# Moving the route tables five blocks later and spacing the gate groups closer in a PEER layer

## What was changed

Three constants change: N0 from 35 to 41, NROUTE from 31 to 36, NTURN from 32 to 37. The 64 groups stand 21/16 blocks apart from block 41 to block 123, where they stood 88/63 blocks apart from block 35 to block 123. The list FILL_AT, which counted steps of the routing and named those after which a fill came, is replaced by a number of fills given to each routing part: none in the subkey tops of the first half of the tokens, five in its `route`, two in each of the eight subkey tops of the second half, and fifteen in its `route`.

```diff
-N0 = 35
-NROUTE = 31
-NTURN = 32
-FILL_AT = (54, 55, 57, 66, 69, 72, 75, 78, 81, 84, 87, 90, 93, 96, 99, 102, 105, 107, 116, 119, 120, 121, 122,
-           123, 125, 126, 127, 128, 129, 130, 131,)
+N0 = 41
+NROUTE = 36
+NTURN = 37
...
-GROUP_AT = [N0 + g * (123 - N0) // 63 for g in range(GN)]
+GROUP_AT = [N0 + g * 21 // 16 for g in range(GN)]
...
-            steps = [0]
-
-            def pace():
-                steps[0] += 1
-                while filled[0] < NROUTE and FILL_AT[filled[0]] == steps[0]:
-                    fill()
-
-            def top16(jobs):
+            def top16(jobs, fills):
                 for o in (0, 8):
                     for vals, _, s in jobs:
                         did(v.max(vals[:, o:o + 8], s))
-                    pace()
+                    if o and fills > 2:
+                        fill()
                     settle()
                     for vals, idx, s in jobs:
                         did(v.max_index(idx[:, o:o + 8], vals[:, o:o + 8], s))
-                    pace()
+                    if fills:
+                        fill()
                     if o == 0:
                         settle()
                         for vals, _, s in jobs:
                             did(v.match_replace(s, vals[:, 0:8], s, TAKEN))
-                        pace()
+                        if fills > 2:
+                            fill()
                     settle()
...
-                    pace()
-                settle()
-                top16([(tv[:, hh, :], ti[:, hh, :], cand[:, hh, :]) for hh in range(PH)])
+                if t:
+                    fill()
+                settle()
+                top16([(tv[:, hh, :], ti[:, hh, :], cand[:, hh, :]) for hh in range(PH)], 4 * t)
...
                                         ALU.is_equal))
-                    pace()
+                    if t or part and h0:
+                        fill()
                     settle()
                     did(v.tensor_tensor(eqh, eqh, cande[:, h0:h1, 0:n].unsqueeze(2).to_broadcast([P, nh, HK, n]), ALU.mult))
-                    pace()
+                    if t or part and h0:
+                        fill()
                     settle()
                     did(v.tensor_reduce(tfp, eqh, AX_X, ALU.add))
-                    pace()
+                    fill()
...
-                pace()
+                if t:
+                    fill()
                 settle()
...
             for b in range(0, 2 * PH, 2):
-                subkey_tops(1, b)
+                subkey_tops(1, b, 2)
```

More of the change, by code:

```diff
@@ L1500, in top16, with subkey_tops @@
                             did(v.match_replace(s, vals[:, 0:8], s, TAKEN))
-                        pace()
+                        if fills > 2:
+                            fill()
                     settle()
-            def subkey_tops(t, b):
+            def subkey_tops(t, b, fills):
                 dve.wait_ge(sk_saved, 2 * PH * t + b + 2)
-                top16([(V[:, t, i, :], IX[:, t, i, :], sc[t][:, i, :]) for i in (b, b + 1)])
+                top16([(V[:, t, i, :], IX[:, t, i, :], sc[t][:, i, :]) for i in (b, b + 1)], fills)
             dve.wait_ge(trig, 2)
@@ L1581, in _ @@
             for b in range(0, 10, 2):
-                subkey_tops(0, b)
+                subkey_tops(0, b, 0)
             def route(t):
@@ L1687, in block_gate @@
                 v.tensor_tensor(a, gel[:, c % 2, 0:n], a, ALU.mult).then_inc(gated, 1)
-            assert filled[0] == NROUTE and steps[0] >= FILL_AT[-1]
+            assert filled[0] == NROUTE
             while filled[0] < N0 - 1:
```

## What the kernel has to compute

```python
qh = (xt @ w_query).reshape(T, PEER_HEADS, PEER_KEY_DIM)
s1 = jnp.einsum('thd,nd->thn', qh[..., :half], sub_keys_1)
s2 = jnp.einsum('thd,nd->thn', qh[..., half:], sub_keys_2)
v1, i1 = lax.top_k(s1, PEER_TOPK)
v2, i2 = lax.top_k(s2, PEER_TOPK)
cand = (v1[..., :, None] + v2[..., None, :]).reshape(T, PEER_HEADS, PEER_TOPK * PEER_TOPK)
cand_idx = (i1[..., :, None] * PEER_N_KEYS + i2[..., None, :]).reshape(T, PEER_HEADS, PEER_TOPK * PEER_TOPK)
top_s, top_j = lax.top_k(cand, PEER_TOPK)
experts = jnp.take_along_axis(cand_idx, top_j, axis=-1).reshape(T, PEER_HEADS * PEER_TOPK)
gate = jax.nn.softmax(top_s.astype(jnp.float32), axis=-1).reshape(T, PEER_HEADS * PEER_TOPK)
...
u = expert_u[ec]
a = jax.nn.gelu(jnp.einsum('cd,ced->ce', xc, u).astype(jnp.float32), approximate=False)
return jnp.einsum('ce,ced->cd', (gc * a).astype(x.dtype), expert_v[ec])
```

## Where the time went without the edit

| | before |
|---|---|
| median of 3 runs | 1006.56 us (1002.79 to 1006.61) |
| the profiled execution's own time | 1006.61 us |
| its span | 1004.7 us |
| TensorE busy | 988.7 us (98%) |
| VectorE busy | 749.8 us (75%) |
| ScalarE busy | 517.4 us (51%) |
| GpSimd busy | 294.8 us (29%) |

### Profiler output for the unedited kernel

How to read it: one execution, slowest core, us unless ns; L and a number is a source line. 1 busy time by engine, 2 the same in 40 slices (tenths; PEclk the granted TensorE clock), 3 DMA queues, 4 the chain that set the end, 5 groups by cost and what they waited for, 6 DMA issues and landing times.

```text
span 1004.7 us, 17510 instructions
## 1 busy us (share of the span) xinstructions
PE 988.7 (98%) x6258; PEld 865.8 (86%) x6258; DVE 749.8 (75%) x1870; ACT 517.4 (51%) x1105; POOL 294.8 (29%) x363
## 2 busy tenths in 40 slices
PE   9999999999999999999999999999999999999996
PEld 4467865999999999999999999988888888888885
DVE  1167343789999788899999999766666666666668
ACT  1245342233445788888888888543334333343341
POOL 1000000000000599999999999000000000000000
PEclk9999899999999999999999999999999999999999
DMA  9833200693555544454454444665555555555541
GB/s 331 328 128 145 84 22 1 212 330 121 181 186 188 169 157 160 168 166 154 165 169 155 166 164 154 244 232 193 196 198 189 192 196 197 191 190 195 199 171 42
DMA packets 48758, 176.52 MB, mean 176 GB/s; under 512 B 5137, under 2 KB 6177, under 8 KB 47521
## 3 DMA queue, kind: packets, MB, share of 16 engines
q1 hardware_dynamic: 48272, 173.82, 50.5%
q0 software_dynamic: 400, 1.58, 0.5%
HBM read 174.33 MB, written 1.05 MB: 175 GB/s over the span
## 4 chain that ended last, share of the span: by engine, by line
PE 92%; DVE 4%; POOL 3%; issue 1%; ACT 1%; DVEq 0%
PE ps L464 90%; POOL hot L450 2%; POOL pair L446 1%; PE ps L648 1%; DVE pair L1666 1%; DVE lo L1478 0%; DVE xs L1755 0%; DVE xs L1749 0%; DVE arena L1743 0%; DVE slab L1676 0%; DVE xs L1740 0%; PE ps L543 0%; PE ps L688 0%; DVE arena L1680 0%; DVE hi L1478 0%
## 5 line engine op out<-in xcount | busy, mean ns | idle before, releaser
L464 PE MATMUL ps<-x1hl,hi 128*128 128x256 f32 x2248 | 373.1, 283 | 0.0
L464 PEld LDWEIGHTS ps<-x1hl,hi 128*128 128x128 f32 x2248 | 329.9, 192 | 0.0
L464 PE MATMUL ps<-hi,ahl 128*128 128x512 f32 x992 | 265.3, 389 | 0.0
L1186 ACT CAST hi<-slab 128x1024 fp32r<-128x1024 f32 x128 | 135.0, 1055 | 204.7 <-PE ps L464 204.6
L464 PE MATMUL ps<-x1hl,lo 128*128 128x256 f32 x824 | 233.1, 283 | 0.0
L464 PEld LDWEIGHTS ps<-hi,ahl 128*128 128x128 f32 x992 | 186.1, 188 | 38.6
L450 POOL TENSOR_SCALAR hot<-slab 128x128 fp32r<-128x128 f32 x224 | 199.2, 905 | 0.0
L446 POOL TENSOR_SCALAR pair<-slab 128x128 fp32r<-128x128 f32 x128 | 94.2, 747 | 334.9 <-DVE slab L1658 334.0
L464 PEld LDWEIGHTS ps<-x1hl,lo 128*128 128x128 f32 x824 | 158.2, 192 | 0.0
L1699 DVE TENSOR_TENSOR lo<-slab,hi 128x1024 fp32r<-128x1024 f32 x128 | 156.0, 1219 | 0.0
L464 PE MATMUL ps<-lo,ahl 128*128 128x512 f32 x496 | 152.6, 389 | 0.0
(11 more groups left out here) (197 smaller groups left out, 852.7 us busy)
## 6 DMA issues: line engine op xcount, KB each, us to landing
slab<-in_uT SPq DMA_DIRECT2D x128, 512.0 KB, 3.3
slab<-in_pv SPq DMA_DIRECT2D x128, 512.0 KB, 3.3
arena<-in_wq SPq DMA_DIRECT2D x32, 512.0 KB, 5.3
arena<-in_w_tok SPq DMA_DIRECT2D x2, 2048.0 KB, 16.2
arena<-in_w_out SPq DMA_DIRECT2D x1, 4096.0 KB, 13.6
arena<-in_w_tok SPq DMA_DIRECT2D x4, 512.0 KB, 8.0
arena<-in_w_tok SPq DMA_DIRECT2D x1, 1792.0 KB, 19.1
slab<-in_xT SPq DMA_DIRECT2D x4, 256.0 KB, 7.3
```

The costliest lines, as they stand in the source:

```text
L464: return nc.tensor.matmul(o, lhsT, rhs, start=start, stop=stop, skip_group_check=True)
L1186: nc.scalar.copy(hi[:, v_hi_slot(c), :], raw[:, v_slot(c), :]).then_inc(v_hi, 1)
```

## On the chip

Slower: a run takes 0.56% more time than it did.

The changed kernel takes 1011.61 us (1010.97 to 1012.46), the kernel before 1006.59 us in the same comparison: 1.0056 times as long, 95% interval 1.0041 to 1.0070, slower by 5.0 us. The forecast was 1020.5 us, in a range of 1015 to 1026.

A forecast was written before the change was run, and what follows sets the result against it. GpSimd was taken to bound the stage of the groups. Its start 13.6 + 2 us later, less about 1 us of vanishing waits and a little GpSimd speed, made 14 us: 1006.6 + 14 = 1020.5 us, range 1015 to 1026.

The forecast's parts named there:

- who sets the pace: In GpSimd's stage: TensorE needs 4.33 us a group, GpSimd 4.56, so TensorE waits some 0.2 us in each group.
- the later start: Start of GpSimd's one-hots: 13.6 us later from five blocks, plus some 2 us for an added rounding and fill.
- The block term: Ahead of GpSimd's stage: routes turned before block 37 instead of 32, five blocks or 13.6 us later.
- The added rounding and fill: Block 39, ahead of GpSimd's start: ScalarE's rounding of 1.04 us and VectorE's subtraction of 1.26 us add some 2 us.
- The new distribution of fills over the routing: In the routing: VectorE's added fills fit into the five blocks of respite.
- GpSimd's time per group: In GpSimd's stage: 291.6 us for 64 groups, 4.56 us each; no arithmetic leaves GpSimd.
- a little GpSimd speed: In GpSimd's stage: a small gain if VectorE is less dense, within the deductions from 13.6 + 2; not sized separately.
- strongest counter-case: In GpSimd's stage: fewer fills per group shrink groups to about 4.33 us, giving back 14 us, leaving 1006; no chance given.
- the slack behind the last group: After the last group, before block 123: the same five blocks and the whole output pass follow, the pass keeping its length.
- waits that vanish: GpSimd's waiting for TensorE, 1.0 us in all before the change: about 1 us taken off the sum.

## Looking back

### Why the prediction was right in its direction and wrong in its size

**The main cause.** GpSimd's stage is the time from its first one-hot to its last. Expert blocks that run outside it are time that GpSimd cannot use. The change puts 41 blocks ahead of the first group instead of 35 and leaves five behind the last, so six more blocks lie outside its stage. Its start moves 16.3 us later against the first expert block (111.90 instead of 95.57 us); its stage shrinks from 291.62 to 283.63 us, and 1.8 us come back behind it. That sums to 6.5 us more for the expert blocks. The kernel is 5.0 us slower, less than 6.5: in the profiled executions the changed kernel reached its blocks 1.8 us sooner, at a higher granted clock in a stretch ahead of the change (0.89 against 0.84 between 100 and 120 us). With the tighter spacing alone, and the table as early as before, the kernel was 10.1 us slower than the one before in the same comparison (1015.03 against 1004.89 us); with the stage moved two blocks later at the old spacing it took 1003.63 us, the same as before within the interval. So it is not the lateness of the table that costs, but that the 64 groups are squeezed into 82 blocks instead of 88.

**Right: who sets the pace.** The prediction said that groups 21/16 of a block apart ask for one-hots faster than GpSimd makes them. The chain that ended last shows it: GpSimd's share rose from 3% to 27%, and TensorE's recorded wait for it from 0.3 to 3.6 us. The recorded waits hold only part of what is lost. Matmuls of the expert blocks start 0.12 us apart, so 24 take 2.88 us; 128 blocks, 64 groups at 0.48 and the turn of the routes at 0.57 make 399.9 us. The blocks took 404.35 us before and 410.90 after, so TensorE lost 4.4 us before, and 11.0 after. The prediction had put a block at 2.73 us and a group's four matmuls at 0.75; the two slips nearly cancel, 4.33 us a group against 4.26 with the measured 2.88 and 0.48.

**Right: the later start.** Five blocks, and 2 us for ScalarE's rounding and VectorE's fill of block 39 (the subtraction that gives the remainder of `u`), were to delay GpSimd by 15.6 us; it was 16.3. The block term was taken 0.15 us a block too short: 44 records in a 5 us window count the matmuls that overlap its edges, while their starts give 2.88 us a block and 14.4 for five. The added rounding and fill came out at 1.95 us: from the turn of the routes (335.26 us before, 347.83 after) to GpSimd's first one-hot it is 3.33 us before and 5.28 after. The new distribution of fills over the routing delays nothing, as forecast: the turn comes 106.62 us after the first expert matmul, and 37 blocks at 2.88 us are 106.56.

**Wrong: GpSimd's time per group was taken as fixed.** The prediction kept 4.56 us for each of 64 groups and left only "a little GpSimd speed". They took 4.43 us, 8.0 us less in all. GpSimd's time is not its own: a one-hot beside no VectorE instruction takes 578 ns from start to start, and 352 of them would take 203.5 us. Of the other 88.2 us in the kernel before, 74.8 lie in 89 one-hots that end 0.37 to 0.45 us after one of VectorE's 90 fills in the stage, 12.1 in 65 that end about as long after the short multiply by which VectorE gates a single block, and 1.0 is waiting for TensorE. After the change it is 68.1 us in 83 one-hots beside 84 fills, 11.7 us, and 0.2. So the fills gave back 6.8 of the 8.0 us: six blocks fewer in the stage are six fills fewer, 5.0 us at 0.84 each, and the remaining ones cost a little less each. The prediction named the effect as its strongest counter-case, but gave it either nothing or everything; the runs gave about half of its 14 us. Turning the fill's subtraction into a scaling that takes 748 ns instead of 1,283 shortened GpSimd's work by 30.5 us and made the changed kernel faster than the kernel before (1001.01 against 1004.89 us), with 0.4 us lost in the blocks instead of 11.0. It is thus VectorE's fill above all that stretches GpSimd's work.

**Wrong: the slack behind the last group.** About 1 us was taken off for waits that vanish. In the kernel before, the last group's gates started 2.1 us after GpSimd's end, since TensorE was late itself; in the changed kernel 0.25 us after. That took off 1.9 us, and 0.8 us of GpSimd's waits went within its stage. Where the forecast had 15.6 less some 1.6, 14 us, the blocks show 16.3 less 8.0 less 1.8, 6.5 us. (Added to 1006.6, 14 us make 1020.6, not 1020.5.)

**Open.** Putting the changed kernel's groups 4/3 of a block apart returned 1.8 us where 3.9 were expected. Its stage grew by 3.4 us for two more blocks: 1.6 us in one-hots behind fills, 0.7 behind the gating of blocks, and 1.1 in GpSimd's recorded waits for TensorE (1.3 us instead of 0.2). The stages of 84, 86 and 90 fills last 283.6 and 284.6, 287.1, and 291.0 and 291.6 us, some 1.2 us a block; what goes beyond the fill's 0.84 is mostly such waits (none to 0.2 us with 84 fills, 1.0 and 2.6 with 90). The tighter spacing alone cost the blocks 8.5 us and the change 6.5, though both leave 46 blocks outside: GpSimd starts 16.33 us later in the change, where six blocks would be 17.28, and its stage is 1.0 us shorter. Why that stage is shorter was not tried.

### What to carry to other kernels

When two engines are balanced, spreading the work of the slower one over more of the other's time is worth more than starting it at a more convenient moment: here each block outside GpSimd's stage costs 2.88 us of TensorE, and the stage is shorter by only 1.2 to 1.7 us for it. Where an engine's instructions have a duration that varies for one shape, find what runs when the long ones begin before taking the mean as a price. To price pipelined matmuls, take the spacing of their starts in the timeline, not the count in a short window.

### What the runs showed of the hardware

GpSimd's one-hots of 128 x 128 are held up by some VectorE instructions, and for the fill it matters which of the two began first. Alone a one-hot takes 578 ns from start to start in the kernel before. The 74 that began while a fill ran took 1,368 ns on average and ended 0.45 us after the fill in the median; 18 that had begun 0.1 us or more before a fill, with no gate multiply running by then, took 578. A short instruction holds them up too. VectorE's gate multiply of one block, which reads two SBUF tiles, began 0.04 us into 15 one-hots of the kernel before that had only pair scalings beside them otherwise, and they lasted the longer, the more elements it had, up to 754 ns from start to start. The shortest and the longest (GpSimd's row, then VectorE's):

```profile
356.62 0.60 POOL L446 TENSOR_SCALAR pair<-slab 128x128 fp32r<-128x128 f32 x1
356.66 0.16 DVE L1687 TENSOR_TENSOR arena<-gel,arena 128x12 f32<-128x12 f32 x1
...
562.69 0.77 POOL L450 TENSOR_SCALAR hot<-slab 128x128 fp32r<-128x128 f32 x1
562.73 0.34 DVE L1687 TENSOR_TENSOR arena<-gel,arena 128x192 f32<-128x192 f32 x1
```

With only VectorE's 363 ns pair scalings beside them they take 580 ns, and with only its 0.41 us sums and a group's half-microsecond gate multiply 578 to 579. That multiply reads two SBUF tiles as well, but there it began 0.12 us or more after the one-hot; in the kernel after, a one-hot that began 0.13 us after such a multiply had, with no fill beside it, took 635. The Trainium skill's "GPSIMD Engine Reference" (section 8, Key points) says that GpSimd shares its SBUF interfaces with VectorE and contends with VectorE instructions that have two SBUF inputs or run in a 2-port mode. The trace agrees for the fill and for the gate multiply of a block, which both read two SBUF tiles. The scaling of one tile of 1,024 elements a partition (748 ns) held one-hots up too, although it has one input: 24 that began while it ran took 953 ns on average, and one that had begun 0.19 us before it took 1,029. Which mode it ran in no run here shows.
